# The first half of a deferred down projection in deep groups of 22 matmuls

### What is the reference?

```python
h = rmsnorm(x) ; qa,ka,va,qb,kb,vb,qm,gates = split(h @ w_in)
x = x + w_out( sum_b sigmoid(gate_b) * (o_b @ w_o_b) )     # branches A (band), B (differential), M (memory)
h = rmsnorm(x)                                             # x is (SEQ=2048, 1024) for each prompt sequence
a, g = split(h @ w_up)                                     # D_FF = 2816 = 22 * 128
y = (gelu(causal_dwconv3(a)) * g) @ w_down                 # (SEQ, 2816) @ (2816, 1024)
x = x + y
```

### What was edited?

For each column half the down projection had 12 groups of 8, 8 or 6 matmuls (three parts by four row tiles), each added to the rows. Now the first half (cg = 0) has four groups of 22 matmuls that go through the three parts, 8, 8 and 6 matmuls in three steps one behind the other, with one addition to the rows. A turn isn't put between the steps of such a group. The second half stays as it was. The places of groups in the attention steps are worked out from a length of 4 steps for a deep group and 2 for another. The casting loads of tile 1 that follow a deep group's parts are issued by GpSimd behind the fourth deep group.

```diff
         if prompt(n) and defers(n - 1):
-            out += [("dn", (cg, part, i), k1 - k0) for cg in range(2) for part, (k0, k1) in enumerate(DN_K) for i in range(4)]
+            out += [("dn", (0, None, i), NFF) for i in range(4)]
+            out += [("dn", (1, part, i), k1 - k0) for part, (k0, k1) in enumerate(DN_K) for i in range(4)]
...
-        places = [0, 1, 2, 3][0:G]
-        for u in range(4, 12):
-            m = round((G - 4) * sum(size[4:u + 1]) / sum(size[4:])) - round((G - 4) * sum(size[4:u]) / sum(size[4:])) if G else 0
-            assert 2 * m <= size[u]
-            places += [E[u - 1] + 1 + (x * size[u]) // m for x in range(m)]
+        G, first = len(groups), 4 if runs_late(n) else 0
+        places, spent = list(range(first)), 0
+        for g in range(first, G):
+            places.append(first + spent * (len(its) - 1 - first) // sum(steps_of(x) for x in groups[first:]))
+            spent += steps_of(groups[g])
...
-            if turns:
+            if turns and not done:
                 ops.append(("turn", turns.pop(0), 0, True))
             elif g < G and places[g] <= i:
-                ops += [("fill", g, k, k + 1 == groups[g][2]) for k in range(groups[g][2])]
-                g += 1
+                K, deep = groups[g][2], groups[g][2] == NFF
+                k1 = [k for _, k in DN_K if k > done][0] if deep else K
+                ops += [("fill", g, k, k + 1 == K) for k in range(done, k1)]
+                g, done = (g + 1, 0) if k1 == K else (g, k1)
...
+    def steps_of(group):
+        return 4 if group[2] == NFF else 2
...
+                if deep and j[2] == 3 and kw + 1 == K and not full:
+                    m.then_inc(*v.up("pe_late", ("slot", load_no[key])))
...
-            r = xt[:, i, cg * 512:(cg + 1) * 512]
-                                ).then_inc(*v.up("d_late", free, ("acc", n, cg, part, i), *([("res2", n - 1, i, cg)] if part == 2 else [])))
+                                ).then_inc(*v.up("d_late", free, *([("acc", n, cg, part, i)] if part is not None else []), *([("res2", n - 1, i, cg)] if part in (2, None) else [])))
...
-                    p_cast(*loads[load_no[(0, ("dn", to[0], to[1])) if what == "dn" else (1, ("in", {"ka": 1, "tva": 2, "qa": 0}[what]))] + NRING])
+                    for part in range(3) if what == "dn" and to[1] is None else (to[1],) if what == "dn" else (None,):
+                        p_cast(*loads[load_no[(0, ("dn", to[0], part)) if what == "dn" else (1, ("in", {"ka": 1, "tva": 2, "qa": 0}[what]))] + NRING])
```

More of the change, by code:

```diff
@@ L779, in bank7_plan @@
         its, groups = items(n), fills(n)[0:count_in_bank7(n)]
-        G, E = len(groups), ends(its)
-        size = [E[u] + 1 - (E[u - 1] + 1 if u else 0) for u in range(12)]
-        places = [0, 1, 2, 3][0:G]
-        for u in range(4, 12):
-            m = round((G - 4) * sum(size[4:u + 1]) / sum(size[4:])) - round((G - 4) * sum(size[4:u]) / sum(size[4:])) if G else 0
-            assert 2 * m <= size[u]
-            places += [E[u - 1] + 1 + (x * size[u]) // m for x in range(m)]
-        assert len(places) == G
-        plan, turns, g = [], [], 0
+        G, first = len(groups), 4 if runs_late(n) else 0
[3 more added lines that the diff above has]
+            spent += steps_of(groups[g])
+        plan, turns, g, done = [], [], 0, 0
         for i in range(len(its) + 12):
@@ L791, in bank7_plan @@
             ops = []
-            if turns:
+            if turns and not done:
                 ops.append(("turn", turns.pop(0), 0, True))
             elif g < G and places[g] <= i:
-                ops += [("fill", g, k, k + 1 == groups[g][2]) for k in range(groups[g][2])]
-                g += 1
+                K, deep = groups[g][2], groups[g][2] == NFF
+                k1 = [k for _, k in DN_K if k > done][0] if deep else K
+                ops += [("fill", g, k, k + 1 == K) for k in range(done, k1)]
+                g, done = (g + 1, 0) if k1 == K else (g, k1)
+                assert i < len(its)
             plan.append(ops)
@@ L804, in count_in_bank7 @@
     def count_in_bank7(n):
-        its, G = items(n), len(fills(n))
-        return min(G - 2, 4 + (len(its) - 4) // 2) if G else 0
+        its, groups = items(n), fills(n)
+        G, first = len(groups), 4 if runs_late(n) else 0
+        return max([G1 for G1 in range(G - 1) if sum(steps_of(x) for x in groups[first:G1]) <= len(its) - 2 - first] + [0])
+    def steps_of(group):
+        return 4 if group[2] == NFF else 2
     def tail(n):
@@ L851, in t_bank7 @@
             kind, j, K = fills(n)[x]
+            deep = kind == "dn" and j[1] is None
             if kind == "dn":
-                key, m0 = (n - 1, ("dn", j[0], j[1])), n - 1
+                part = [p for p, (k0, k1) in enumerate(DN_K) if k0 <= k < k1][0] if deep else j[1]
+                key, kw = (n - 1, ("dn", j[0], part)), k - DN_K[part][0] if deep else k
+                K = DN_K[part][1] - DN_K[part][0]
             else:
-                key, m0 = (n, ("in", {"ka": 1, "tka": 1, "tva": 2, "qa": 0}[kind])), n
+                key, kw = (n, ("in", {"ka": 1, "tka": 1, "tva": 2, "qa": 0}[kind])), k
             wv = wview(*key, 0, K, 512)
+            if kw == 0:
+                t_slot(*key)
             if k == 0:
-                t_slot(*key)
                 if kind == "dn":
@@ L863, in t_bank7 @@
             if kind == "dn":
-                m = pe.e.matmul(ps[7][:, :], lhsT=U[:, DN_K[j[1]][0] + k, j[2] * 128:(j[2] + 1) * 128], rhs=wv[:, k, :], start=(k == 0), stop=full)
+                m = pe.e.matmul(ps[7][:, :], lhsT=U[:, DN_K[part][0] + kw, j[2] * 128:(j[2] + 1) * 128], rhs=wv[:, kw, :], start=(k == 0), stop=full)
+                if deep and j[2] == 3 and kw + 1 == K and not full:
+                    m.then_inc(*v.up("pe_late", ("slot", load_no[key])))
             elif kind in ("ka", "qa"):
```

### Where does the old version spend its time?

How to read it: one execution, slowest core, us unless ns; L and a number is a source line. 1 busy time by engine, 2 the same in 40 slices (tenths; PEclk the granted TensorE clock), 3 DMA queues, 4 the chain that set the end, 5 groups by cost and what they waited for, 6 DMA issues and landing times.

```text
span 3064.7 us, 52856 instructions; the slowest of 8 cores (3035.9 to 3064.7 us)
## 1 busy us (share of the span) xinstructions
PE 2722.8 (89%) x17306; PEld 1393.8 (45%) x17564; DVE 1494.7 (49%) x2904; ACT 1252.8 (41%) x2246; POOL 475.8 (16%) x875
## 2 busy tenths in 40 slices
PE   6677799999999999999799989999999999996766
PEld 3233344454444444454345444444445454444654
DVE  2252545465454734464546555564547345452334
ACT  3232344333553356433333344335523464322832
POOL 1012101210012110210021101210031002211510
PEclk9869999999999999999999999999999999997978
DMA  8978868745125441545245523552254313678966
GB/s 216 222 124 196 186 210 155 221 168 199 55 101 191 169 155 50 177 161 199 76 156 181 197 69 119 195 184 95 79 199 166 136 63 127 186 194 240 158 168 221
DMA packets 103748, 487.41 MB, mean 159 GB/s; under 512 B 11756, under 2 KB 32028, under 8 KB 62236
## 3 DMA queue, kind: packets, MB, share of 16 engines
q1 hardware_dynamic: 53728, 355.69, 33.8%
q0 software_dynamic: 33760, 91.01, 17.0%
q10 hardware_dynamic: 15996, 37.32, 3.2%
HBM read 481.82 MB, written 81.35 MB: 184 GB/s over the span
## 4 chain that ended last, share of the span: by engine, by line
PE 71%; DMA 10%; DVE 8%; issue 5%; ACT 4%; POOL 1%; DVEq 0%; ACTq 0%; POOLq 0%; SPq 0%
PE ps L466 21%; PE ps L1514 18%; PE ps L474 7%; PE ps L864 7%; PE ps L949 4%; PE ps L928 3%; PE ps L866 2%; DMA s_ring<-wslots 2%; DMA s_wk<-xp 2%; PE ps L1572 2%; PE ps L868 2%; DMA s_kbT<-cbk 1%; DVE s_wk L1064 1%; DMA pm_v<-s_stg 1%; ACT s_pT L997 1%
## 5 line engine op out<-in xcount | busy, mean ns | idle before, releaser
L1514 PE MATMUL ps<-s_Q,s_ring 128*128 128x512 bf16 (+2 forms) x3496 | 650.4, 346 | 56.5 <-DVE s_Q L424 28.5
L466 PE MATMUL ps<-s_hT,s_ring 128*128 128x512 bf16 (+1 forms) x2735 | 572.7, 367 | 51.5 <-DMA s_ring<-wslots 18.6
L1514 PEld LDWEIGHTS ps<-s_Q,s_ring 128*128 128x128 bf16 x3552 | 339.3, 101 | 350.1 <-issue 63.7
L466 PEld LDWEIGHTS ps<-s_hT,s_ring 128*128 128x128 bf16 x2784 | 266.3, 101 | 344.5 <-issue 65.8
L1004 ACT ACTIVATE s_pT<-ps,s_biasB 128x1024 bf16<-128x1024 f32 (+1 forms) x320 | 278.9, 904 | 162.9 <-PE ps L928 162.1
L1456 DVE TENSOR_TENSOR s_wk<-ps,s_wk 128x512 f32<-128x512 f32 (+1 forms) x216 | 139.1, 647 | 346.2 <-PE ps L466 316.6
L864 PE MATMUL ps<-s_ring,s_U 128*128 128x512 bf16 x1068 | 266.2, 389 | 35.4 <-DVE s_xt L883 17.8
L1443 ACT ACTIVATE s_wk<-ps,s_bg 128x512 f32<-128x512 f32 (+1 forms) x216 | 139.0, 651 | 338.8 <-PE ps L466 336.8
L997 ACT ACTIVATE s_pT<-ps 128x1024 bf16<-128x1024 f32 (+3 forms) x256 | 180.8, 742 | 187.5 <-PE ps L928 167.9
L1599 ACT ACTIVATE s_abuf<-ps 128x512 f32<-128x512 f32 (+1 forms) x198 | 110.8, 560 | 330.1 <-PE ps L1514 329.7
L949 PE MATMUL ps<-s_vb,s_pT 128*128 128x129 bf16 x2176 | 190.2, 225 | 11.4 <-DVE s_wk L1064 5.8
(11 more groups left out here) (179 smaller groups left out, 3250.5 us busy)
## 6 DMA issues: line engine op xcount, KB each, us to landing
s_ring<-wscr SPq DMA_DIRECT2D x192, 1024.0 KB, 5.4
s_ring<-wscr SPq DMA_DIRECT2D x64, 1152.0 KB, 5.7
s_wk<-xp SPq DMA_DIRECT2D x56, 512.0 KB, 5.9
s_ring<-wslots POOLq DMA_DIRECT2D x26, 1024.0 KB, 13.4
wscr<-s_ring SPq DMA_DIRECT2D x18, 1024.0 KB, 8.8
s_xt<-xp POOLq DMA_DIRECT2D x32, 512.0 KB, 5.2
y_p<-s_xt ACTq DMA_DIRECT2D x32, 512.0 KB, 4.2
s_ring<-wscr SPq DMA_DIRECT2D x16, 768.0 KB, 4.2
```

The source lines that it names most:

```text
L466: m = pe.e.matmul(bk[:, 0:ncols], lhsT=wv[0:kpart, k, c0:c0 + 128], rhs=rhs(k), start=(k == 0), stop=(k == K - 1))
L1514: m = pe.e.matmul(bank(key)[:, c0:c1], lhsT=wv[:, k, (cc % 2) * 128:(cc % 2 + 1) * 128], rhs=hF[:, k, c0:c1], start=(k == 0), stop=(k == K ...
```

### How fast was the old version?

| | us |
|---|---|
| median of 3 runs | 3069.9 (3068.53 to 3073.81) |
| the profiled execution | 3065.77, span 3064.7 |
| PE busy in the span | 2722.8 (89%) |
| DVE busy | 1494.7 (49%) |
| ACT busy | 1252.8 (41%) |
| stretch 470:590 (most of tile 1's attention): PE busy, DVE busy, DMA share | 110.86 of 120.00, 69.44, 0.83 |
| stretch 770:920 (tile 2): the same | 138.69 of 150.00, 73.94, 0.23 |

### What was predicted before the run?

The prediction took attention with filled groups to be bound by TensorE, its matmuls unchanged and only its waits able to move. It summed 24 us added and 8 removed to 16 us slower: 3086 us, range 3064 to 3106.

### Faster or slower?

Slower: a run takes 1.1% more time than it did.

The changed kernel takes 3103.4 us against 3069.9 us: 1.0108 times the kernel before, 95% interval 1.0091 to 1.0126, some 33 us slower.

The account below looks back on a forecast made before the run.

Parts of the forecast that it names:

- Tile 1's casts: In tile 1, deep groups hold all three ring slots, exposing two casting loads: waits of 8 and 16 us, 24 added.
- Tiles 2 to 7 hold the ring: In tiles 2 to 7, loads of about 5 us should fit the near 7 us between a slot's release and need.
- The gain of fewer additions: In seven tiles, 56 fewer VectorE additions give back 10 us of TensorE's waits; 8 us gained after holding turns back.
- The strongest way to the other side: Casts land sooner, tile 1 waits under 5 us, fewer additions win 15 us: 3059 us; faster by over 0.2%, chance 0.17.

### Why was the prediction wrong?

It named the right side, and half of the size: 16 us slower forecast, 33 measured. The main cause of the measured outcome stood in no term of it.

**Left out: the places of the groups.** The prediction costed what a group is, not where the new rule puts it, and treated the rewritten placement as neutral. The old rule opened every attention unit with a group of matmuls; the new one spreads groups evenly over all steps, and a unit that opens without one runs into VectorE's normalization of the unit before, 2.2 us long for a unit of branch B. It cost 36 us. The two other terms are 11 us of loss by tile 1's casts and 14 us of gain, and together they are the 33 measured. With the deep groups kept and only the places put back so that each unit opens with a group, the kernel fell from 1.0108 to 0.9990 times the kernel before; with the new places and the old groups of one part it took 1.0122 times. Of 49 openings 20 have no group in the changed kernel, 26 with the new places alone, none before. TensorE's waits behind the normalization were 20.6 us before, 46.3 in the changed kernel, 56.5 with the new places alone and 17.7 in the kernel that put places and tile 1 right (core 2 of before, then cores 5, 5 and 0, the slowest of each). The waits grew by 25.7 us in the changed kernel, less than the 36; matmuls at the lower clock behind such waits are part of the rest, and how large a part was measured in tile 5 alone (below). The diff had it to see: the old rule's places begin at `E[u - 1] + 1`, the first step of unit u.

**Tile 1's casts: the mechanism right, the term oversized.** The prediction said that a deep group holds all three ring slots and that in tile 1, where the loads are casts of 13 to 16 us, this would cost 24 us, 8 at the first deep group and 16 behind the fourth. With tile 1 alone put back to groups of one part, at places that open each unit, the kernel fell by 0.35%, 11 us, and no wait for a cast was left in tile 1's attention. The first wait was 2.8 us on core 5 and 3.4 on core 0, not 8: the cast of 768 KB was issued even 6 us later than counted (490.78 on core 5, where the last late group had ended at 484.7), behind a multiplication of branch B on GpSimd, but it landed in 8.5 us, not in the 16.2 of the page before. The second was 11.9 us on core 5. The waits cost clock too: it stood at its lower level for 20.5 us of tile 1's attention (median of the cores), where before it did for 1.7. The timeline of GpSimd there, and then of PE:

```profile
523.58 0.58 POOL L253 DMA_DIRECT2D wscr<-wslots  x1
525.70 0.55 POOL L248 DMA_DIRECT2D s_ring<-wslots  x1 [1.55 <-PE ps L874]
528.04 0.54 POOL L248 DMA_DIRECT2D s_ring<-wslots  x1 [1.78 <-PE ps L874]
529.82 0.53 POOL L248 DMA_DIRECT2D s_ring<-wslots  x1 [1.25 <-PE ps L874]
```

```profile
530.87 0.36 PE L961 MATMUL ps<-s_va,s_pT 128*128 128x65 bf16 x6
543.14 3.37 PE L874 MATMUL ps<-s_ring,s_U 128*128 128x512 bf16 x8 [11.92 <-DMA s_ring<-wslots]
```

The prediction had the cast issued only when the fourth deep group is done. In the program it stands there, but GpSimd runs ahead of TensorE: it already stood at that instruction, waited 1.55 us for the slot and issued at 525.70, during the group. So the cast waited for its slot, and not for the end of the group; a copy of 1 MB had been issued 2.1 us ahead of it in the same queue, and how much of its 17 us to landing is that copy was not taken apart. Before that the 16 DMA engines had stood idle, as the ring was full (the DMA view of core 5 in 505 to 520 us: busy tenths, then GB/s):

```profile
DMA  9996100000000000000000000010000000000000
GB/s 393 448 377 246 82 16 0 0 0 0 0 0 0 0 0 0 0 0 0 0 0 0 0 0 0 0 44 0 0 0 0 0 0 0 0 0 0 0 0 0
```

**Tiles 2 to 7 hold the ring: right.** No matmul of a deep group waited for a load there: on every core the changed kernel's waits of that line for loads are two, both for casts in tile 1. So the lead of near 7 us over a load of about 5 us was enough.

**The gain of fewer additions: there, its size not measured by itself.** 8 us were forecast. The kernel with deep groups in tiles 2 to 7, tile 1 split and each unit opened by a group is 0.45%, 14 us, faster than the kernel before, with 48 additions fewer. By tile, attention is shorter by 4.0 us each in tiles 4 and 5, 2.0 in tile 6, 1.3 in tile 1 and 0.9 in tile 2, and not shorter in 3 and 7. The waits for additions fell by 8.2 us, from 26.5 to 18.3. In tile 5 TensorE's idle time is 8.5 us where it was 11.6 (cores with all their records, both at full clock). But the places are not quite those of before either: tile 1 has no deep group here and is 1.3 us shorter all the same. Nor was tile 4's other plan taken apart, with three groups in the tail instead of four.

**The strongest way to the other side** was that casts land sooner in an idle queue and that VectorE's shorter line wins more. Casts did land sooner, in 8.5 us for the first on core 5, but tile 1's waits for them were 6.4 to 7.5 us on four cores and 13.8 to 15.3 on the other four, on none under the 5 us that this way needed. The second happened in part. Both drown in the 36 us of the places.

### What carries over to other kernels?

Work that is laid between the steps of another stage has two jobs: it gets itself done, and it covers that stage's own waits. When a rule that places it is rewritten, even spacing is no neutral choice: print the old and the new plan side by side, mark the steps that need cover (here the openings of units, where PSUM banks change hands), and cost each that loses it. And an accumulation that runs across several slots of a ring needs, in slots or in steps, the lead of a load on top of its own depth, for the slowest kind of load that this ring ever sees.

### What did the runs show of the hardware?

Short waits can cost twice. In tile 5 of the changed kernel, core 0, a wait of 1.78 us was followed by eight matmuls in 3.01 us where such eight take 1.89, and the granted clock stood at its lower level, 1.2 of 2.4 GHz, for 3.4 us (timeline, PE):

```profile
1851.97 3.01 PE L874 MATMUL ps<-s_ring,s_U 128*128 128x512 bf16 x8 [1.78 <-DVE s_xt L895]
1854.92 0.61 PE L940 MATMUL ps<-s_Q,s_kaT 64*128 64x512 bf16 x2
```

On this core 6.05 of the 8.3 us that tile 5 lost are matmuls at the lower clock. The Trainium skill, "TensorE: Matmul & The Clock Gate", section "A second HAM failure mode: psum-queue depth-cycling", tells of a kernel whose small idle times between groups of matmuls, at changes of PSUM bank, make the clock go back and forth; the trace agrees, with four falls in tile 5's attention here and none before. But the same waits don't always bring a fall. All cores ran this plan with the same 4.5 us of waits at the openings, and tile 5 took 128.0 us on core 5, with 3.4 us at the lower level, 129.1 on cores 3 and 6, with 6.8, and 132.4 on the others, with 13.7. In tile 1 on core 5 eight matmuls behind a wait of 1.78 us took 1.89 us, the full clock. What decides it was not tested.

The same cast took up to twice as long on some cores as on others. On core 5 the first cast behind the deep groups was issued at 525.70 and awaited until 543.14, 17.4 us; on core 0 it was issued at 518.86 and let TensorE go on at 528.32, 9.5 us. Its time to landing was 8.9 to 9.5 us on cores 0, 2, 4 and 6 and 17.2 to 17.8 on cores 1, 3, 5 and 7, which begin tile 1's attention later than the other core of their pair (0 and 1, 2 and 3, and so on). In the kernel with deep groups at good places the four cores 1, 3, 5 and 6, which began it later than the other core of their pair there, took 145 to 147 us for tile 1's attention, and the other four 135 to 137. The Trainium skill, "HBM Reference", section "Specifications (TRN2)", says that the two cores of a pair share their HBM domain's bandwidth; the traces fit this, but no run here took one core of a pair away, so that sharing is the reason is argued and not shown. On core 5 the copy ahead of the cast was also nearer, issued 2.1 us before it and not 3.7 as on core 0.
